# Triangular inverses of a gated delta rule in 64x64 blocks for pairs of heads, two recurrence chains, and the squares before the MLP added on GpSimd

**Profile.** How to read it: one execution, slowest core, us unless ns; L and a number is a source line. 1 busy time by engine, 2 the same in 40 slices (tenths; PEclk the granted TensorE clock), 3 DMA queues, 4 the chain that set the end, 5 groups by cost and what they waited for, 6 DMA issues and landing times. The chain is left out here.

```text
span 2564.4 us, 32868 instructions
## 1 busy us (share of the span) xinstructions
PE 2486.1 (97%) x12932; PEld 2037.2 (79%) x12932; DVE 1296.6 (51%) x2164; ACT 1040.0 (41%) x2201; POOL 1106.3 (43%) x815
## 2 busy tenths in 40 slices
PE   7999999999999999989999999999999999899998
PEld 5788888777778888777888887777777788777886
DVE  4677774673431111257677646734386511466453
ACT  5555542444343223244556435433443332323332
POOL 2323233334646556433233233346465564234554
PEclk9999999999999999989999999999999999789999
DMA  3211112222222222222111121223124322352222
GB/s 129 66 50 50 50 42 66 66 66 83 90 72 93 94 96 91 73 76 65 43 58 50 42 66 60 73 83 106 60 96 131 129 97 91 116 159 92 93 92 81
DMA packets 76505, 207.56 MB, mean 81 GB/s; under 512 B 16704, under 2 KB 27712, under 8 KB 75840
## 3 DMA queue, kind: packets, MB, share of 16 engines
q1 hardware_dynamic: 76352, 205.47, 24.8%
HBM read 194.95 MB, written 10.49 MB: 80 GB/s over the span
## 5 line engine op out<-in xcount | busy, mean ns | idle before, releaser
L807 POOL TENSOR_TENSOR wL<-raw,wH 128x512 fp32r<-128x512 f32 x672 | 920.6, 1392 | 1217.0 <-ACT wH L800 1216.7
L800 ACT ACTIVATE wH<-raw 128x512 fp32r<-128x512 f32 x672 | 386.8, 623 | 788.2 <-PE ps L827 781.4
L825 PE MATMUL ps<-hH,wH 128*128 128x512 f32 (+1 forms) x1664 | 695.6, 418 | 10.2 <-DVE tmp L1591 3.8
L826 PE MATMUL ps<-hL,wH 128*128 128x512 f32 (+1 forms) x1664 | 663.1, 398 | 0.0
L827 PE MATMUL ps<-hH,wL 128*128 128x512 f32 (+1 forms) x1664 | 662.8, 398 | 0.0
L825 PEld LDWEIGHTS ps<-hH,wH 128*128 128x128 f32 (+1 forms) x1664 | 315.1, 189 | 84.5 <-issue 22.8
L827 PEld LDWEIGHTS ps<-hH,wL 128*128 128x128 f32 (+1 forms) x1664 | 314.0, 189 | 78.9 <-issue 2.0
L826 PEld LDWEIGHTS ps<-hL,wH 128*128 128x128 f32 (+1 forms) x1664 | 315.6, 190 | 61.8 <-issue 1.4
L825 PE MATMUL ps<-OH,wH 128*128 128x512 f32 x576 | 230.8, 401 | 4.6 <-DVE acc L1619 1.8
L827 PE MATMUL ps<-OH,wL 128*128 128x512 f32 x576 | 227.8, 396 | 0.0
L826 PE MATMUL ps<-OL,wH 128*128 128x512 f32 x576 | 227.8, 395 | 0.0
(11 more groups left out here) (380 smaller groups left out, 3491.3 us busy)
## 6 DMA issues: line engine op xcount, KB each, us to landing
raw<-w SPq DMA_DIRECT2D x345, 512.0 KB, 3.3
mats<-matsD SPq DMA_DIRECT2D x4, 1408.0 KB, 6.6
x<-xT SPq DMA_DIRECT2D x8, 256.0 KB, 7.9
matsD<-Cd SPq DMA_DIRECT2D x8, 256.0 KB, 2.5
matsD<-wide SPq DMA_DIRECT2D x4, 512.0 KB, 3.5
mats<-lagsD SPq DMA_DIRECT2D x32, 64.0 KB, 6.2
outT<-acc SPq DMA_DIRECT2D x8, 256.0 KB, 2.2
matsD<-tab SPq DMA_DIRECT2D x8, 128.0 KB, 1.8
```

The lines of the kernel that those rows point to most:

```text
L800: act.activation(weights_at(slot)[0][:, k, :], raw[:, j % RAW, k, :], ACT.Copy).then_inc(high_done, 1)
L807: pool.tensor_tensor(low[:, k, :], raw[:, j % RAW, k, :], high[:, k, :].bitcast(F32), ALU.subtract).then_inc(low_done, 1)
L825: pe.matmul(out, wh, rH[:, t, :], start=(t == 0), stop=False)
L826: pe.matmul(out, wh, rL[:, t, :], start=False, stop=False)
```

**Timings so far.**

- median of 3 runs: 2567.79 us (2567.4 to 2571.97)
- the profiled execution's own time: 2566.15 us
- its span: 2564.4 us
- PE (matmuls) busy: 2486.1 us, 97%
- PEld (weight loads) busy: 2037.2 us, 79%
- DVE busy: 1296.6 us, 51%
- ACT busy: 1040.0 us, 41%
- POOL busy: 1106.3 us, 43%

**Reference program.**

```python
# hybrid_layer, run twice
h = rmsnorm(x, pre_mix_g); proj = h @ w_in           # q, k, v, z of 8 DeltaNet heads, windowed attention, gates
y_a = deltanet_branch(...) @ w_up_dn
y_b = swa_sink_branch(...) @ w_up_sw
x = x + rmsnorm((sigmoid(gate_a) * y_a + sigmoid(gate_b) * y_b) @ w_o, post_mix_g)
h2 = rmsnorm(x, pre_mlp_g)                           # needs the sum of x*x over the 1024 channels
x = x + rmsnorm(square(relu(h2 @ w_ff1)) @ w_ff2, post_mlp_g)

# gated_delta_rule, per head and chunk
L = where(strict, kb @ k.T * decay, 0)
u = solve_triangular(I + L, v * beta);  w = solve_triangular(I + L, kb * exp(g))
a_intra = q @ k.T * decay
# recurrence over the chunks of a head
v_new = u - w @ state
o = (q * exp(g)) @ state + a_intra @ v_new
state = state * exp(g_last) + (k * exp(g_last - g)).T @ v_new
```

**Change tried.**

- A: only blocks of 64 are inverted by doubling (five levels instead of six), both diagonal 64x64 blocks of a chunk as separate matmuls on partitions 0 to 63 and 64 to 127. Heads go in pairs (0,1), (2,3), (4,5), then 6 and 7 alone. The off-diagonal 64x64 block comes from two more products (`plast`, `qlast`), and ScalarE copies the diagonal blocks into XT.
- B: heads of even and odd number are two chains, each with its own state, PSUM regions and semaphore. XT, AT, qd, kd and vb have four places instead of three, LTm three instead of two. All products of the state share one 128-column PSUM region per chain.
- D: Gram matrices of k and q, and the turns of k and v, are made one after the other in one PSUM bank.
- MLP opening: GpSimd adds the squares of tiles 0 to 6; TensorE then sums that total and the square of tile 7, instead of the eight squares.
- The order of all stages is made anew by the same scheduler with new estimated lengths.

```diff
-LEVELS = (2, 4, 8, 16, 32, 64)
+LEVELS = (2, 4, 8, 16, 32)
+BLK = 64
+A_GROUPS = [(0, 1), (2, 3), (4, 5), (6,), (7,)]
+GROUP_OF = {h: g for g, heads in enumerate(A_GROUPS) for h in heads}
+SLOT = [0, 1, 2, 3, 0, 1, 2, 0]
+TAKEN = [next((g for g in range(h - 1, -1, -1) if SLOT[g] == SLOT[h]), None) for h in range(HEADS)]
...
-D_STAGES = ["square", "sums", "qscale", "turnkv", "ksum", "root", "recip", "dscale", "copykv", "rows", "diff", "exps", "qdec",
-            "gram", "masked", "first", "minus"]
-
-
-def turn_stages(v):
-    return {len(LEVELS) - 1: [], len(LEVELS) - 2: ["turn", "copy"]}.get(v, ["flip"])
-
-
-A_STAGES = ["flipi"] + [f"{s}{v}" for v in range(len(LEVELS)) for s in ["p", "pmask", "q", "update"] + turn_stages(v)]
+D_STAGES = ["square", "sums", "qscale", "turnk", "ksum", "root", "copyk", "turnv", "recip", "dscale", "copyv", "rows", "diff", "exps",
+            "qdec", "gramk", "maskk", "first", "minus", "gramq", "maskq"]
+
+
+A_STAGES = (["flipi"] + [f"{s}{v}" for v in range(len(LEVELS))
+                         for s in ["p", "pmask", "q", "update"] + (["flip"] if v < len(LEVELS) - 1 else [])]
+            + ["turn", "copy", "plast", "copylast", "qlast", "negate"])
...
-    special = {("N", "highs"): 2.5, ("N", "adds"): 3.0, ("A", "update"): 0.45, ("A", "turn"): 0.45, ("A", "p"): 0.9, ("A", "q"): 0.9, ("B", "v"): 0.25, ("B", "r"): 0.7,
+    special = {("N", "highs"): 2.5, ("N", "adds"): 3.0, ("A", "update"): 0.45, ("A", "turn"): 0.6, ("A", "p"): 1.1, ("A", "q"): 1.1, ("A", "plast"): 0.6, ("A", "qlast"): 0.6,
+               ("A", "copy"): 2.0, ("A", "copylast"): 0.6, ("A", "negate"): 0.6,
...
+        psS = [ps[:, 4, 0:P], ps[:, 7, 0:P]]
+        psO = [ps[:, 5, :], ps[:, 3, :]]
...
+        def blocks(m, bank, heads):
+            return m[:, bank, 0:len(heads) * CH * BLK].rearrange("p (c n) -> p c n", n=BLK)
+
+        def of_group(heads):
+            return XB[:, heads[0] % 4:heads[0] % 4 + len(heads), :, :].rearrange("p h c n -> p (h c) n")
...
-                if t >= 2:
-                    act.wait_ge(ssq_done, n + t - 1)
+                if t >= 2 and added == 0:
+                    act.wait_ge(sq_added, max(1, t - 2))
+                elif t >= 2:
+                    act.wait_ge(ssq_done, (1 if n else 0) + t - 1)
                 act.activation(sq[:, t % 2, :], x[:, t, :], ACT.Square).then_inc(sq_done, 1)
+
+        def square_adds(pool):
+
+            for t in range(1, KT - 1):
+                pool.wait_ge(sq_done, t + 1)
+                if t > 1:
+                    pool.wait_ge(sq_added, t - 1)
+                pool.tensor_tensor(sq_total, sq[:, 0, :] if t == 1 else sq_total, sq[:, t % 2, :], ALU.add).then_inc(sq_added, 1)
...
+        def square_sums(pe):
+
+            pe.wait_ge(sq_added, KT - 2)
+            column_sums(pe, sq_total, 0, 2)
+            pe.wait_ge(sq_done, KT)
+            column_sums(pe, sq[:, (KT - 1) % 2, :], 1, 2).then_inc(ssq_done, 1)
...
-                        elif kind == "A" and s.startswith("copy"):
+                        elif kind == "A" and s == "copy":
+                            heads = A_GROUPS[j]
+                            n = len(heads) * CH
+                            for h in heads:
+                                if TAKEN[h] is not None:
+                                    act.wait_ge(scan_stage[TAKEN[h] % 2], B[TAKEN[h] % 2].end(TAKEN[h]))
+                            act.wait_ge(inverse_stage, A.before(j, "turn"))
+                            for h in heads:
+                                for b in (lower, upper):
+                                    act.activation(XT[SLOT[h]][b, :, b], XB[b, h % 4, :, :], ACT.Copy)
                             act.wait_ge(inverse_stage, A.before(j, s))
-                            act.activation(Xi[:, :, :], chunks(psA[:, 0, :]), ACT.Copy).then_inc(inverse_stage, 1)
+                            act.activation(Xi[lower, 0:n, :], blocks(psA, 0, heads)[lower], ACT.Copy).then_inc(inverse_stage, 1)
+                        elif kind == "A" and s == "copylast":
+                            act.wait_ge(inverse_stage, A.before(j, s))
+                            n = len(A_GROUPS[j]) * CH
+                            act.activation(Pm[upper, 0:n, :], blocks(psA, 0, A_GROUPS[j])[upper], ACT.Copy).then_inc(inverse_stage, 1)
...
-                        elif kind == "A" and s[:-1] in ("pmask", "update", "flip"):
+                        elif kind == "A" and (s[:-1] in ("pmask", "update", "flip") or s == "negate"):
+                            heads = A_GROUPS[j]
+                            n = len(heads) * CH
                             if s == "flipi":
-                                v.wait_ge(gram_stage, D.end(j))
+                                v.wait_ge(gram_stage, D.before(heads[-1], "minus") + 1)
                             v.wait_ge(inverse_stage, A.before(j, s))
-                            flat = XT[:, j % 3, :, :].rearrange("p c n -> p (c n)")
-                            if s.startswith("flip"):
-
-                                ins = v.transpose(Xi[:, :, :].rearrange("p c n -> p (c n)"), flat)
+                            flat = of_group(heads).rearrange("p c n -> p (c n)")
+                            if s == "negate":
+                                for i, h in enumerate(heads):
+                                    ins = v.tensor_scalar(XT[SLOT[h]][lower, :, upper], blocks(psA, 0, heads)[lower, i * CH:(i + 1) * CH], -1.0, None,
+                                                          ALU.mult)
+                            elif s.startswith("flip"):
+
+                                ins = v.transpose(Xi[:, 0:n, :].rearrange("p c n -> p (c n)"), flat)
                             elif s.startswith("pmask"):
                                 lev = int(s[-1])
-                                m = k_("levels")[:, lev * P:(lev + 1) * P]
-                                ins = v.tensor_tensor(Pm[:, :, :], chunks(psA[:, 0, :]), over_chunks(m), ALU.mult)
+                                m = k_("levels")[:, lev * BLK:(lev + 1) * BLK]
+                                ins = v.tensor_tensor(Pm[:, 0:n, :], blocks(psA, 0, heads), over_chunks(m, n), ALU.mult)
                             else:
                                 b = LEVELS[int(s[-1])]
                                 xt = second_half(flat, b)
-                                ins = v.tensor_tensor(xt, xt, second_half(psA[:, 1, :], b), ALU.subtract)
+                                ins = v.tensor_tensor(xt, xt, second_half(psA[:, 0, 0:n * BLK], b), ALU.subtract)
...
-                            if tile == OPENING[-1] and s < PARTS - 2 or tile == OPENING[0] and s >= PARTS - 2:
-                                x_sum(pe, 0, s)
+                            if tile == OPENING[0] and s == PARTS - 1:
+                                square_sums(pe)
...
-                        elif kind == "A" and s[:-1] in ("p", "q", "turn"):
-                            h = j
-                            pe.wait_ge(inverse_stage, A.before(h, s))
-                            for c in range(CH):
-                                cc = slice(c * P, (c + 1) * P)
-                                if s.startswith("turn"):
-                                    ins = pe.transpose(psA[:, 0, cc], XT[:, h % 3, c, :], ident)
-                                elif s[0] == "p":
-                                    ins = pe.matmul(psA[:, 0, cc], LTm[:, h % 2, c, :], Xi[:, c, :], start=True, stop=True)
+                        elif kind == "A" and (s[:-1] in ("p", "q") or s in ("turn", "plast", "qlast")):
+                            pe.wait_ge(inverse_stage, A.before(j, s))
+                            xb = of_group(A_GROUPS[j])
+                            for i in range(len(A_GROUPS[j]) * CH):
+                                c, lt = i % CH, LTm[A_GROUPS[j][i // CH] % 3]
+                                cc = slice(i * BLK, (i + 1) * BLK)
+                                if s == "turn":
+                                    ins = pe.transpose(psA[lower, 0, cc], xb[lower, i, :], ident[lower, lower])
+                                elif s == "plast":
+                                    ins = pe.matmul(psA[upper, 0, cc], lt[lower, c, upper], Xi[lower, i, :], start=True, stop=True)
+                                elif s == "qlast":
+                                    ins = pe.matmul(psA[lower, 0, cc], Pm[upper, i, :], xb[upper, i, :], start=True, stop=True)
                                 else:
-
-                                    b = LEVELS[int(s[-1])]
-                                    ins = pe.matmul(second_half(psA[:, 1, cc], b), Pm[:, c, :], second_half(XT[:, h % 3, c, :], b),
-                                                    start=True, stop=True)
+                                    for b in (lower, upper):
+                                        if s[0] == "p":
```

(84 more changed lines are left out.)

191 lines of the change are left out of this document (94 added, 97 removed), and 7 rows, old and new, of the table special.

**Estimate beforehand.** The prediction took TensorE's own time in the DeltaNet heads as the bound. From 2567.8 us it took 60 for the inverse and 10 for the squares, and added 2 for additions and waits: 2500 us, range 2470 to 2530.

**After the run.** Change in run time: -0.49%.

The changed kernel takes 2555.67 us, median of 8 runs (2551.74 to 2561.53), beside 2568.07 us for the kernel before (8 runs). The ratio is 0.9951, interval 0.9940 to 0.9962: 12.4 us less, against a forecast of 68 less. It is faster by half a per cent, clear of the noise, but lies far above the forecast range of 2470 to 2530 us.

A forecast was written before the change was run, and what follows sets the result against it.

The forecast's parts named there:

- The saving on the inverse: DeltaNet inverse on TensorE: five levels of 64x64 blocks remove 48 us, or 77 if quadrants overlap; 60 us taken.
- the 44 ns: Step per record read from the 64-column-weight product, used for 180 records of the new inverse: 7.9 us, 127 in all.
- the same sum: Inverse on TensorE: 175 us before, less the new records at 44 ns each, 127 us; removes 48 us.
- what counts is TensorE's own time per product, not the chains' length: DeltaNet heads: TensorE bounds the kernel, busy 99.86 of 100 us at full clock, so its time per product decides.
- 2 us put down for new waits: Added 2 us because GpSimd gains six additions per layer in the MLP opening and the new order may open waits.
- A busy share of 99.9%: DeltaNet stretches: TensorE busy 99.86 of 100 us, DVE 76 and ScalarE 57 at most, so TensorE bounds the kernel.
- The squares: MLP opening: 24 sums of two records fewer in each layer, 96 x 104 ns, 10 us less.
- The strongest way to the other side: Inverse: 64x64 products keep the 106 ns step, 2880 records take 305 us instead of 175, kernel about 2690; slower 0.05.

**Why the prediction was wrong.**

**The main cause: the DeltaNet part stayed as long as it was, because the time that the smaller blocks took from TensorE was given back, all of it, as idle time and as time at the lower clock.** The part (from the first projection matmul of a layer to the up-projection that follows the heads) lasted 416.3 us before and 418.0 after in the first layer, 417.4 and 416.9 in the second. With the squares alone put back on TensorE the changed kernel took 2571.2 us, no less than the kernel before (2566.9 beside it): the whole gain of 12 us comes from the small second half of the change.

Point by point:

- *The saving on the inverse came out at the size forecast, in part by luck.* The prediction took 60 us off TensorE for the inverse in the two layers. Counted from each record's start to the next, without idle time and at full clock, the products and turns of the inverse fell from 83.8 to 55.2 us per layer, 57 us in all. The 64x64 products do keep a far shorter step, 31.5 and 29.0 ns for P and Q (the two products of each doubling level) against 112 and 106 ns. The luck lies in the 44 ns that the prediction read off a product with 64-column weights: the mean of that group mixes both levels of the clock, and its run at full clock has 31 ns. With 31 ns for all 2880 records the same sum gives 86 us; the corner's products and the turns at about 62 ns, and the ends of the runs, kept the saving at 57. Other groups, the large matmuls and the recurrences among them, took 6.7 us more in the first layer, for which the prediction had no term, so that only 22 us of that layer's work were really gone (409.5 to 387.6 us).
- *The step that failed: "what counts is TensorE's own time per product, not the chains' length", with 2 us put down for new waits.* In place of 2 us came 28 us of idle time (6.8 to 20.3 us in the first layer, 6.8 to 20.8 in the second) and about 17 us by the clock. The clock's share is worked out from the stretches at 1.2 GHz. In the first layer there are three, of 6.8, 10.2 and 10.2 us: two begin in the idle time at the end of a pair's recurrences, the third right behind an idle gap in head 6's recurrence. TensorE worked 20 us in them at half speed, which costs 10 us; the second layer adds another 7, beyond the 3 that it cost there in the kernel before. The Trainium skill, page "TensorE: Matmul & The Clock Gate", section "HAM oscillation — how this bites in real kernels", puts the price of throttled matmuls at half their time; this trace comes near it, with 1.98 us against 1.15 us for 32 records of P, 42% of the longer time.
- *A busy share of 99.9% was read as proof that TensorE sets the time.* It was not. With a third of the products of the z projection left out, 30 us of TensorE's time, the kernel before became only 17 to 18 us faster. The scheduler had filled TensorE to the brim with whatever was at hand, while an inverse was under way without a break from 93 to 408 us, 6.6 us to a level. That the chains were about as long as the engine's work is the reading that fits this; which chain took over where z was cut was not isolated.
- *But a saving on the inverse is not lost by nature.* With P and Q left out for one of four chunks in seven of eight heads of the kernel before, 37 us of TensorE's time, the kernel took 2534.5 us, 33 less, and the clock stayed at 1.00. What the prediction didn't look at is the structure that came with the smaller blocks. Heads in pairs get their inverse together, so head 0's recurrence starts at 167 us (132 before) and two recurrences end together at 197 to 199 us (head 0's ended at 170 before). All that waits for a recurrence then waits longer and comes at once: the place for head 4's matrices, the key buffer of head 4, and, worst, the place for head 7, which is head 4's, as it was before; head 4's recurrence now ends at 357 us instead of 331. In the first layer the changed kernel is 19 us ahead of the kernel before at 185 us, and loses that lead in three steps, around 200, 270 and 375 us.
- *How much of it is shown.* With head 7 given another place (some heads' results are lost for it, the amount of work is the same), the changed kernel took 2539.8 us, 16 less. Head 7's first Gram product (of its keys with themselves, which the inverse needs) started at 355 instead of 375 us, and the third step was gone. With a key buffer for every head as well it took 2533.4 us, 22 less, which is half of the 44 us of work that the change took from TensorE. More key buffers alone brought nothing (2555.6 us): the values of head 4 still came only 5 us sooner, and head 7 still waited for its place. Making the inverses one head at a time was no cure (2567.3 us): eight in a row fill the part again. Making the Gram matrices one after the other in one PSUM bank cost nothing (2561.1 us when the kernel before does it, 6 faster).
- *What stays open:* the other half. The run with both kinds of room still has 13.6 us of idle time and a clock of 0.99 in the first layer's part, 6.8 us of idle more than before. No inverse runs in it for 37 and again for 38 us, until the Gram matrices of the next pair's second head are there (190 and 272 us). A fifth place, which would free head 4 of head 0, was not tried, nor was an order of stages made from other estimated lengths; that the lower clock is a cost of its own was read from the traces and not isolated.
- *The squares* were sized at 10 us; they brought 12 by the traces. The run without them is 15.5 us slower, but there the traced execution loses some 6 us in the third block, where the squares have no part. The strongest way to the other side, small products that keep the long step, did not come about. What nearly led there was another one: new waits as large as the saving.

**What to carry to other kernels.**

An engine that is 99.9% busy under a static order is filled, which is not the same as being the limit. Look for a chain that runs without a break through the same stretch, and ask what buffers it holds until its end. Look up the same instruction in both traces along the time: it shows where a lead is won and where it is lost. A saving bought with batching (pairs here) delays the first result, and with it every place and buffer behind it; count their releases in time, not only the work. When idle time opens on TensorE, price it once as idle and once more by the granted clock of the stretch behind it.

**What the hardware showed.**

- A 64x64 fp32 product, two records, has a step of 31.5 ns per record with 64 columns and 29.0 ns with 32 when neighbours alternate between the two diagonal quadrants, and 62.5 ns when they all lie in one quadrant (the corner's products). The Trainium skill, page "TensorEngine Tiling (Array Packing)", section "Tiling Modes", says that different tiles can run weight loads and matmuls in parallel; the factor of two here agrees. A product with 128x64 weights has 31 ns at full clock; its group mean of 44 ns holds runs at both clock levels (1.17 us at full clock and 2.03 us at 1.2 GHz for the same 32 records).
- With 128-column weights the step is 104 to 112 ns whether 1, 64 or 128 columns move: halving the columns alone, as Q does before, gains next to nothing.
- In the first layer of the changed kernel the lower clock came in or right behind clusters of short idle gaps on TensorE, of which the longest was 3.1, 2.9 and 1.3 us, and lasted 6.8, 10.2 and 10.2 us.
